# Score products over 64 rows each, the two components in turn, in a hybrid attention decoder step

**Trace summary.** One profiled execution on the slowest core, in us unless ns is written; L12 is line 12 of the kernel. 1 busy time (PEld: TensorE's weight loads), 2 busy tenths in 40 slices (PEclk: granted clock), 3 DMA queues, 4 the chain that ended last, 5 costly groups with the idle time before them and its releaser, 6 DMA issues. The chain is left out here.

```text
span 731.2 us, 13054 instructions; the slowest of 8 cores (718.1 to 731.2 us)
## 1 busy us (share of the span) xinstructions
PE 651.5 (89%) x5308; PEld 560.6 (77%) x5308; DVE 273.1 (37%) x767; ACT 219.7 (30%) x469; POOL 84.0 (11%) x100
## 2 busy tenths in 40 slices
PE   0389988899999999899899989897999879999995
PEld 0268866676887976797778967795877879999995
DVE  2944254464342064414433163411352443222102
ACT  3732343453232242324314242320243221000110
POOL 2440001232223112111110112000000000000000
PEclk9999998999999999999999999999899989999998
DMA  7564446777557645143314133004974758888880
GB/s 179 168 187 149 141 164 223 254 246 243 175 173 224 210 154 192 56 134 116 116 58 131 58 124 116 2 9 110 320 262 124 227 170 266 283 286 279 292 316 38
DMA packets 35020, 127.47 MB, mean 174 GB/s; under 512 B 5728, under 2 KB 9344, under 8 KB 31328
## 3 DMA queue, kind: packets, MB, share of 16 engines
q1 hardware_dynamic: 25200, 87.46, 36.5%
q0 software_dynamic: 9760, 39.16, 17.0%
HBM read 124.10 MB, written 7.96 MB: 181 GB/s over the span
## 5 line engine op out<-in xcount | busy, mean ns | idle before, releaser
L725 PE MATMUL p_z<-p_whi,h_hi 128*128 128x256 f32 x728 | 217.1, 298 | 37.9 <-DVE p_wlo L1072 16.8
L725 PE MATMUL p_z<-p_wlo,h_hi 128*128 128x256 f32 x728 | 208.4, 286 | 0.0
L725 PE MATMUL p_z<-p_whi,h_lo 128*128 128x256 f32 x728 | 207.8, 285 | 0.0
L725 PEld LDWEIGHTS p_z<-p_whi,h_hi 128*128 128x128 f32 x728 | 140.1, 192 | 60.1 <-issue 21.2
L725 PEld LDWEIGHTS p_z<-p_whi,h_lo 128*128 128x128 f32 x728 | 140.9, 194 | 0.1
L725 PEld LDWEIGHTS p_z<-p_wlo,h_hi 128*128 128x128 f32 x728 | 139.8, 192 | 0.0
L1472 PE MATMUL m_b<-m_h,ring 128*128 128x136 f32 x704 | 84.6, 284 | 3.9 <-DVE m_h L1587 3.9
L1472 PEld LDWEIGHTS m_b<-m_h,ring 128*128 128x128 f32 x704 | 84.1, 194 | 4.3 <-issue 4.0
L1072 DVE TENSOR_TENSOR p_wlo<-p_raw,p_whi 128x512 fp32r<-128x512 f32 x84 | 54.9, 689 | 43.5 <-ACT p_whi L904 41.5
L668 POOL DMA_INDIRECT p_pages<-cache_v,p_rows x32 | 30.4, 949 | 214.0 <-PE p_z L826 142.8
L904 ACT ACTIVATE p_whi<-p_raw 128x512 fp32r<-128x512 f32 x84 | 49.7, 628 | 13.3 <-PE p_z L725 8.1
(11 more groups left out here) (228 smaller groups left out, 722.5 us busy)
## 6 DMA issues: line engine op xcount, KB each, us to landing
ring<-w_own SPq DMA_DIRECT2D x94, 512.0 KB, 5.0
p_raw<-w_sections SPq DMA_DIRECT2D x25, 1024.0 KB, 5.9
old_win_sample<-state_win POOLq DMA_DIRECT2D x8, 512.0 KB, 6.5
p_prob<-xT SPq DMA_DIRECT2D x6, 516.0 KB, 5.7
b_kT<-win_kT SPq DMA_DIRECT2D x1, 1664.0 KB, 17.9
p_val<-xT SPq DMA_DIRECT2D x2, 516.0 KB, 9.7
p_raw<-win_v SPq DMA_DIRECT2D x1, 1024.0 KB, 19.3
old_win_sample<-state_win POOLq DMA_DIRECT2D x2, 496.0 KB, 5.6
```

What stands on the lines that cost most here:

```text
L725: mm = nc.tensor.matmul(z[:, 0:CW], a[:, k, tok], b[:, k, :], start=(k == 0 and m == 0), stop=(k == KT - 1 and m == 2))
```

**Old kernel.**

- time, median of 3: 735.14 us (733.68 to 738.09)
- span of the profiled execution, slowest core (core 4): 731.2 us
- spans of the 8 cores: 718.1 to 731.2 us
- mean granted TensorE clock of the cores: 0.980 to 0.989
- PE busy: 651.5 us (89%)
- PEld busy (weight loads): 560.6 us (77%)
- DVE / ACT / POOL busy: 273.1 / 219.7 / 84.0 us
- score products of the differential branch, L773: 64 records, 32 products
- their mask products, L775: 32 records

**Task.**

```python
def diff_attn_prompt(q, k, v, lam):           # q, k: (n, s, heads 8, components 2, 64)
    ...
    def one_block(args):
        blk, qb = args
        qpos = blk * Q_BLOCK + jnp.arange(Q_BLOCK)
        mask = kpos[None, :] <= qpos[:, None]
        sc = jnp.einsum('bqhce,bkhce->bchqk', qb, k).astype(jnp.float32) * ATTN_SCALE
        p = jax.nn.softmax(jnp.where(mask, sc, -jnp.inf), axis=-1)
        a = p[:, 0] - lam * p[:, 1]
        return jnp.einsum('bhqk,bkhe->bqhe', a, vf)
```

**Modification.** Component c of a score product now reads only rows 64c to 64c+63 of `qz` and `kT`. The four score products of a head are issued first, with the two components in turn and each into its own PSUM banks; the four mask products follow. The number of products and their columns stay.

```diff
                         buf = keys_at(NG + h // 2, 0)[0]
                         pe.wait_ge(s_mask, 32)
                         pe.wait_ge(s_tcd, last_turn_of_keys(NG + h // 2))
-                        for c in range(2):
-                            for b in range(0, SEQ, 512):
-                                out = scores[:, c, b:b + 512]
-                                nc.tensor.matmul(out, qz[:, queries_at(NG + h // 2), 2 * (h % 2) + c, :],
-                                                 kT[buf][:, h % 2, b:b + 512], start=True, stop=False)
-                                mm = nc.tensor.matmul(out, identb[:, :], mask[:, b:b + 512], start=False, stop=True)
+                        for b in range(0, SEQ, 512):
+                            for c in range(2):
+                                half = slice(E * c, E * c + E)
+                                nc.tensor.matmul(scores[:, c, b:b + 512],
+                                                 qz[half, queries_at(NG + h // 2), 2 * (h % 2) + c, :],
+                                                 kT[buf][half, h % 2, b:b + 512], start=True, stop=False)
+                        for b in range(0, SEQ, 512):
+                            for c in range(2):
+                                mm = nc.tensor.matmul(scores[:, c, b:b + 512], identb[:, :], mask[:, b:b + 512],
+                                                      start=False, stop=True)
                     mm.then_inc(s_s, 1)
```

**Predicted.** TensorE, busy 248.2 of 268 us, was taken as the bound: seven heads at 1.4 us gave 9.8 us, less 1 us for waits on prob, hence 726.5 us, 8 times in 10 between 721.5 and 733.0.

**Outcome.** Faster: a run takes 1.2% less time than it did.

The kernel takes 726.91 us (median of 4, 726.47 to 728.84) against 735.94 us (median of 4, 733.68 to 738.09) for the kernel before: a ratio of 0.9877 with a 95% interval of 0.9842 to 0.9913, so about 9 us faster. The profiled execution has a span of 724.7 us on its slowest core (core 6); the eight cores lie between 713.9 and 724.7 us.

A forecast was written before the change was run, and what follows sets the result against it.

The forecast's parts named there:

- Gain per head: In each head's score block on TensorE: 1.9 us instead of 3.43, less 0.15 us for shape changes, 1.4 us gained.
- the overlap of the halves: Score products in different row halves run at once: 1.9 us per head instead of 3.43, at best 1.72.
- the two changes of shape: In each head's score block: filling and draining TensorE's array at both changes gives back 0.15 us.
- The work lies on the path: From 259 to 527 us TensorE is busy 248.2 of 268 us, so work taken from it should move the end.
- One head of eight is hidden in the wait for the first gate weights: The seventh head's block (501 to 505 us) precedes a 5.2 us DMA wait; its gain only lengthens that wait.
- 1 us dropped for waits on prob: Of the 9.8 us gained over seven heads, another 1 us is lost to waits of the turns on prob.
- The strongest way to the other side: In the score blocks the halves run in sequence: no gain, 0.15 us lost per head, about 736 us; same 0.13, slower 0.04.
- The order "in turn": In each head's score block, products use 64 rows each, upper and lower in turn, so two halves might run at once.

**Why the prediction came true, and which of its terms did not.**

**The main cause.** The kernel became 9.0 us faster (735.94 to 726.91 us) because the score products of the two components, on rows 0 to 63 and 64 to 127, run side by side in TensorE. Eight records of 512 columns that started 0.43 us apart now start in four pairs, 7 ns within a pair, and a head's block takes 3.04 us instead of 4.46. Both parts of the change are needed. Issuing the four score products ahead of the masks, but over all 128 rows, left the blocks at 4.46 us. 64 rows in the old order, with a mask product between every two products, made them 5.65 us and the kernel 8.3 us slower (ratio 1.0108, 1.0047 to 1.0168). With both components on the same 64 rows the products started one by one again and took 3.63 us to the first mask instead of 1.92.

**Gain per head, forecast 1.4 us: 1.41 measured, by two errors that cancel.** I reasoned from products of 32 columns whose 16 records took 1.00 us, read this as an overlap of 3.4 instead of 4, and priced the overlap of the halves at 1.9 us for what had been 3.43. The overlap is complete: four pairs at 0.43 us are 1.72. It was complete in the 32-column products too: their single records start in fours, 7 ns apart within a four, and what is missing from 4 lies at the ends (the four fours start 0.24, 0.22 and 0.22 us apart, and the full-width product 0.33 us behind the last). And I priced the two changes of shape at 0.15 us a head, from no row, where they cost 0.30 (a product and its mask took 1.374 us with the changes, 1.074 without). 3.43 less 1.72 less 0.30 is 1.41. With masks kept between the products there are four such round trips a head; at 0.15 us each, seven heads would have lost 4.2 us, where the kernel lost 8.3. The Trainium skill, "TensorEngine Tiling (Array Packing)", Key Properties, says that changing the tiling mode drains the engine; this case's extra 0.09 us before the mask and 0.10 us behind it agree with it. So the mechanism was right, and that the gain per head came out within 0.03 us was luck.

**The work lies on the path: right.** TensorE was busy for 248 of 268 us there. Tripling the fifth head's products between the tiles (3.43 us) moved the seventh head from 75.83 to 79.27 us behind it.

**One head of eight is hidden in the wait for the first gate weights: right.** This is the seventh head. On one core, tripling its products left the first gate product 9.8 us behind the last projection tile and shortened the wait from 5.7 to 2.3 us. So 7 x 1.41 = 9.9 us could show: six heads between the tiles, and the eighth, among the gate products, behind which 1.5 us were gained. What ends the wait is not the weights on every core: by the trace it is VectorE's h_own, the gates' other operand, on three of eight cores before and on two after.

**1 us dropped for waits on prob: wrong.** TensorE waits 4.0 us in all for prob, the combined probabilities that it transposes, before and after. Nothing was lost there, since the other engines' chain starts at the end of the same score block and moves with it: two heads between tiles gave 2.81 us, all of 2 x 1.41. From the first score block to the end the median core gained 8.5 us of the 9.9, and what is missing was lost elsewhere, so that the 1 us I dropped hit the total by luck. One part is a stretch of 3.4 us at 1.2 GHz behind a wait of 1.98 us, which stood on one core before and on seven after (two heads gave 1.5 us there, 2.8 elsewhere). I count it as scatter: a kernel with the same instructions up to that point had it on four cores. The other part is 1.0 us at the gates. The first gate product came 0.6 us later behind the last tile (8.4 to 9.0 us, medians of cores that spread from 6.6 to 12.0, which is scatter as well). From there to the eighth head's block it took 0.5 us more. The hidden head's gain lengthens the wait for the gates, and behind the longer waits TensorE ran at 1.2 GHz for a stretch: on five of eight cores before, on all eight after, at 9.3 us to the eighth head without such a stretch and 10.8 to 12.1 with one. A like stretch further on, behind the gates, went from five cores to one and gave 1.3 us back. It stood on four to six cores in the three kernels whose halves did not overlap (the kernel before among them) and on one core of eight in three whose halves did, but on two of the four cores read in the kernel with the seventh head's products tripled. So whether it goes with the change is not shown. Why the clock falls on one core and not on another is open.

**The strongest way to the other side, the halves running one after the other: it did not happen in this order of instructions.** It does happen with a full-height product between the two, or with both on one half.

**The order "in turn" was not what mattered.** The change alternates the two halves, and I took it that they have to. With both products of component 0 ahead of both of component 1 the block took 3.05 us. With six products (12 records) on one half ahead of two on the other, the first record of the other half started ahead of three waiting ones. On this the Trainium skill, "TensorE: Matmul & The Clock Gate", Part 3, has it that matmuls keep strict program order in start and end. The traces here differ, and the measurement decides: the other half's first record, the 13th in the program, started 6 ns behind the 9th, where products on one half never started in pairs.

**What to carry to other kernels.**

In this kernel two products over 64 rows each, in different halves and into different PSUM banks (one bank for both was not tried), cost what one costs; a 64-row product alone costs as much as a 128-row one, plus 0.30 us for going there and back. So collect such products into one run, full-height work behind it, and count the changes of shape. Then ask for each place whether a wait for something else stands behind it, as such a place gives nothing: the seventh head's gain here only lengthened the wait behind it.

**What the runs showed of the hardware that I had not expected.**

- TensorE starts a matmul on the free row half ahead of older ones that wait for the busy half, past three waiting records in blocks of 12 and of 32.
- Between a 64-row product and a 128-row one: 0.09 us more from the last pass to the mask, 0.10 us back, and a first pass of 0.53 us instead of 0.43. From fp32 to bf16 products of the same 64 rows there is no such loss (0.43 us to the first mask).
- bf16 pairs overlap as fp32 pairs do: starts 7 ns apart within a pair, and 0.22 us from pair to pair.
